# Three convolution units carried into the second window, and the squares of two norms on ScalarE

## The chip, the cores and the metric

One Trainium2 chip; the kernel runs the same program on 8 cores, one sequence of the batch on each, with no traffic between the cores. The time of a run is the device time of the slowest core in microseconds. The kernel before took 2884.83 us as the median of 3 runs (2880.77 to 2886.76).

## The reference, cut to what matters

One encoder block over x of shape (8, 4096, 1024). All products take bf16 operands in the kernel.

```
h = RMSNorm_pre(x);  u = h @ W_mix_in                  # 1024 -> 3072
y_conv = GroupRMSNorm(B * conv3(C * h_in))             # 512 channels, three column groups of u
y_att  = SubLN((softmax1 - lambda * softmax2) V)       # 4 heads, ALiBi, 4096 x 4096 scores, two maps a head
x = x + RMSNorm_post(concat(y_conv, y_att) @ W_mix_out)     # "norm 1" in the kernel
h = RMSNorm_pre(x)                                     # "norm 2"
g, v = split(dwconv3(h @ W_up))                        # 1024 -> 5632
x = x + RMSNorm_post((silu(g) * v) @ W_down)           # 2816 -> 1024, "norm 3"
```

## The kernel before, in words

Activations lie with channels on the 128 partitions and positions along the free side. A first stage makes the keys, values and queries for all 4096 positions. Then comes the long stage: 1408 attention *steps*. The positions are cut in 11 chunks of 384 (the last has 256). A chunk is handled in a *window* of 128 steps: 4 heads, 32 key blocks each. In a step TensorE makes two score products (`pe_qk`, L841), ScalarE takes their exponential (`act_exp`, L1092, or L1087 for a block on the diagonal, where VectorE adds the penalty first, L1172), and TensorE adds the six products with the values (`pe_pv`, L853). There are two pairs of PSUM banks for scores, so the scores of step g+2 wait for the exponential of step g (`pe_slot`).

TensorE fills each step with a few matmuls of *dense* products, a single list made by `window_products(c)` and laid over the steps by the class `Dense`. Every dense product is 8 matmuls (11 for D and E):

- H, C, B: one *convolution unit*. There are 36 units (4 channel groups x 9 pieces of 456 positions); each needs the three products, so 24 matmuls of up to 458 columns. Their results go to a DRAM scratch, `yc_s`, and are loaded again for a chunk as the tile `ycw` (`sp_ycw`).
- M: the mixing output of a chunk, 8 products that read `ycw` and the attention output.
- "1", "2", "3": the sums over channels of a norm's squares, which read the tile `sq`.
- G, U: the gate and up halves of the feed-forward layer, 22 pairs. D, E: the down product in two halves, 8 products each, the second added to the first by VectorE in `fb` (L1278).

Window 0 holds the convolution units. Window c handles attention of chunk c and the dense work of chunk c-1, with the last four G, U pairs, D's second half, E and "3" carried to the window behind. After the last window a *tail* holds the remaining products, at `TAIL_RATE` matmuls for each step number.

The order on every engine is fixed when the program is built. Each job of an engine is a generator that yields the step at which its next instruction is due; the engine's program walks the steps and lets all generators that are due emit. `due(kind, b, m)` is the step in which a dense product ends; `by(step, p)` is at latest the start of product p. A queue executes in order, so an instruction that waits holds everything behind it on its engine.

The parts that matter here: `pool_s1` and `pool_s3` make the squares of norms 1 and 3 on GpSimd (L669, L688); `act_s2` makes those of norm 2 on ScalarE (L1069). `act_norm` takes Ln (L1057) and Exp (L1059) of a norm's sum. For each pair j the gate and up results are copied out of PSUM by ScalarE (L1022), the gate is scaled by ScalarE (L1033) and gets its other two taps from VectorE (L1298, L1300), ScalarE takes the tanh at `due + LAG` (`act_t`, L1043), GpSimd multiplies gate and up (`pool_gu`, L734), and VectorE makes `at` (L1335), which the down product reads. The three buffers of a pair (`NGB`) come free when `at` is written.

Of the kernel before, what the change touches and what calls it, by code (L numbers as in the profile page):

```python
# [9 lines left out]
F32 = mybir.dt.float32  # L10
# [11 lines left out]
P_LQ1, P_LK1, P_LQ2, P_LK2 = 225, 289, 353, 417  # L22
P_GROW = 481
NPAR = 609

CB_ID, CB_OD, CB_B64 = 0, 128, 256
NCB = 384
# [18 lines left out]
def pack_params(g_mix_pre, conv_w, g_conv_out, lambda_q1, lambda_k1, lambda_q2, lambda_k2,  # L46
                g_subln, g_mix_post, g_ffn_pre, ffn_conv_w, ffn_conv_b, g_ffn_post):
# [23 lines left out]
def const_tables():  # L71
    cb = np.zeros((128, NCB), np.float32)
    cb[:, CB_ID:CB_ID + 128] = np.eye(128)
# [87 lines left out]
LAG = 5  # L161
TAIL_RATE = 7


def window_products(c):

    out = []
    if c == 0:
        for i in range(NCONV + 1):
            if i < NCONV:  # L170
                out += [("H", i, 0), ("C", i, 0)]
            if 0 < i < NCONV:
# [21 lines left out]
class Dense:  # L194


    def __init__(self, n_steps):
        self.prod, self.start, self.done, self.q = [], [], [], [0] * (n_steps + 1)
        for c in range(NCH):
            todo = window_products(c)  # L200
            turns = [(128 + 2, ("B", NCONV - 1, 0))] if c == 1 else []
            total = sum(UNITS[p[0]] for p in todo)
            pre = PRE if c == 0 else 0
            at, left, count, hold = 0, UNITS[todo[0][0]], 0, 128 + 12 if c == 1 else -1
            for s in range(-1 if c == 0 else 0, 128):
# [27 lines left out]
            assert at == len(todo) and not turns, (c, at, len(todo), turns)  # L233
# [45 lines left out]
def build_program():  # L279
# [7 lines left out]
    par_d = nc.dram_tensor("par", [128, NPAR], F32, kind="ExternalInput").ap()  # L287
    cb_d = nc.dram_tensor("cb", [128, NCB], BF16, kind="ExternalInput").ap()
# [44 lines left out]
    ch = [A.alloc(f"ch{i}", [128, 458], F32) for i in range(2)]  # L333
    hsb = [A.alloc(f"hsb{i}", [128, 458], F32) for i in range(2)]
# [16 lines left out]
    lt = A.alloc("lt", [128, 128], F32)  # L351

# [9 lines left out]
    A.off = OFF_C  # L362
    wd = [A.alloc(f"wd{i}", [128, 11, 128], BF16) for i in range(NWD)]
    ycw = A.alloc("ycw", [128, 4, CW], BF16)
# [67 lines left out]
    with ExitStack() as st:  # L432
# [3 lines left out]
        d_par, d_cb, d_tab, d_wout, d_wup, d_wdn = (S(x) for x in ("d_par", "d_cb", "d_tab", "d_wout", "d_wup", "d_wdn"))  # L436
# [24 lines left out]
        l_s1, a_s2, l_s3, l_m1, l_m3 = (S(x) for x in ("l_s1", "a_s2", "l_s3", "l_m1", "l_m3"))  # L461
# [80 lines left out]
        def sp_ycw(e):  # L542
            for b in range(NCH):
                n = chunk_n(b)
                if b == 0:
                    yield turn_of(NCONV - 1) + 4
                    for d in d_yo:
                        e.wait_ge(d, 16 * NCONV // 4)
                else:
                    yield due("M", b - 1, 7)  # L550
                    e.wait_ge(p_d, p_at("M", b - 1, 7))
                e.dma_start(out=ycw[:, :, 0:n], in_=yc_s[:, :, CW * b:CW * b + n]).then_inc(d_yw, 16)
# [53 lines left out]
        def sp_program(e):  # L606
# [3 lines left out]
            e.dma_start(out=par[:, :], in_=par_d).then_inc(d_par, 16)  # L610
            e.dma_start(out=tab[:, :], in_=tab_d).then_inc(d_tab, 16)
# [13 lines left out]
            for g in range(ST.n + 200):  # L625
# [35 lines left out]
        def pool_s1(e):  # L661
            for b in range(NCH):
                for m in range(8):
                    yield by(due("M", b, m) + 2, "1", b, 0)
                    n = chunk_n(b)
                    e.wait_ge(v_d, v_at("M", b, m))
                    if m == 0 and b > 1:
                        e.wait_ge(p_d, p_at("3", b - 2, 0))
                    e.tensor_tensor(sq[:, m, 0:n], mix[:, m, 0:n], mix[:, m, 0:n], op=ALU.mult).then_inc(l_s1, 1)  # L669

# [8 lines left out]

        def pool_s3(e):  # L680
            for b in range(NCH):
                for m in range(8):
                    yield by(max(due("E", b, m) + 1, due("2", b + 1, 0) + 1 if b + 1 < NCH else 0), "3", b, 0)
                    no = ffn_no(b)
                    e.wait_ge(v_d, v_at("E", b, m))
                    if m == 0:
                        e.wait_ge(p_d, p_at("2", b + 1, 0) if b + 1 < NCH else p_at("3", b - 1, 0))
# [790 lines left out]
```

## Time and profile before

| | |
|---|---|
| median of 3 runs | 2884.83 us (2880.77 to 2886.76) |
| the profiled execution's own time | 2880.31 us |
| its slowest core's span, core 1 | 2878.7 us (all cores 2865.4 to 2878.7) |
| granted TensorE clock, core 1 | 0.965 of full |
| PE busy | 2493.9 us, 87% |
| DVE busy | 1904.9 us, 66% |
| ACT busy | 1877.0 us, 65% |
| POOL busy | 820.4 us, 28% |

TensorE carries the kernel, and no other engine is near full over the whole span. What is above the span in the execution's own time is 1.6 us. The shares are means over stages with different limits: the first stage ends at 257 us, window 0 runs from 257 to 547 us, window 1 to 771 us, windows 2 to 10 to 2695 us, and the tail to the end.

### The profile page before, as it was taken

The numbers are of one execution on the slowest core, as the hardware profiler recorded it, in microseconds if no ns is written. First come the engines' busy times: TensorE is split into PE (matmuls) and PEld (weight loads), VectorE is DVE, ScalarE is ACT, GpSimd is POOL, SyncE is SP. The second block draws the span as 40 slices with busy tenths as digits, with TensorE's granted clock in tenths as the row PEclk, the third lists the DMA queues.
The fourth block names the chain that finished last, engine by engine and source line by source line (L and its number), as shares of the span: only waits on it lengthen the run. The fifth ranks groups of instructions, "written<-read, shape, count | busy, mean of one in ns | idle before, by whom it ended". The sixth has DMA issues, their size and how long they took to land.

```text
span 2878.7 us, 64198 instructions; the slowest of 8 cores (2865.4 to 2878.7 us)
## 1 busy us (share of the span) xinstructions
PE 2493.9 (87%) x19582; PEld 1592.1 (55%) x19582; DVE 1904.9 (66%) x3375; ACT 1877.0 (65%) x2792; POOL 820.4 (28%) x822
## 2 busy tenths in 40 slices
PE   5997988878888889988988998998898998988866
PEld 2443545445565566556655665665665665665544
DVE  3553555547667767767767767767867767768776
ACT  2433555648768768768767767777777777767442
POOL 1333333321133133133132132133133133133242
PEclk9998999989999999999999999999999999999998
DMA  6324433453244344344344344344344344354474
GB/s 163 102 74 69 87 73 85 88 126 105 77 144 135 99 144 138 97 144 130 104 143 127 104 143 122 110 146 128 108 145 129 108 145 128 103 156 140 128 210 143
DMA packets 212166, 349.00 MB, mean 121 GB/s; under 512 B 39776, under 2 KB 105056, under 8 KB 210784
## 3 DMA queue, kind: packets, MB, share of 16 engines
q1 hardware_dynamic: 208672, 319.21, 37.5%
q0 software_dynamic: 3168, 25.69, 5.4%
q8 instruction: 175, 2.87, 0.4%
q14 instruction: 151, 1.24, 0.2%
HBM read 324.36 MB, written 61.34 MB: 134 GB/s over the span
## 4 chain that ended last, share of the span: by engine, by line
PE 52%; DVE 23%; issue 11%; ACT 4%; DMA 4%; POOL 3%; DVEq 1%; SPq 0%; ACTq 0%; POOLq 0%
PE PS L910 10%; PE PS L853 10%; PE PS L841 10%; PE PS L922 6%; PE PS L884 4%; PE PS L897 3%; DVE u L1298 3%; DVE g L1298 2%; PE PS L796 2%; PE PS L798 2%; DVE u L1296 2%; DVE at L1335 2%; PE PS L792 2%; ACT pT L1092 2%; DVE fb L1375 1%
## 5 line engine op out<-in xcount | busy, mean ns | idle before, releaser
L1092 ACT ACTIVATE pT<-PS,tab 128x768 bf16<-128x768 f32 (+1 forms) x1280 | 1099.2, 878 | 238.8 <-PE PS L841 140.3
L910 PE MATMUL PS<-h,w 128*128 128x386 bf16 (+1 forms) x3872 | 781.7, 330 | 68.0 <-DVE fb L1278 28.6
L841 PE MATMUL PS<-qz,kT 128*128 128x384 bf16 (+1 forms) x2816 | 687.7, 327 | 162.4 <-ACT pT L1092 113.5
L853 PE MATMUL PS<-vt,pT 128*128 128x129 bf16 x8192 | 685.8, 222 | 27.3 <-DVE acc L1195 13.9
L853 PEld LDWEIGHTS PS<-vt,pT 128*128 128x128 bf16 x8192 | 576.5, 99 | 216.7 <-issue 51.1
L910 PEld LDWEIGHTS PS<-h,w 128*128 128x128 bf16 x3872 | 383.1, 100 | 330.9 <-issue 111.2
L734 POOL TENSOR_TENSOR u<-g,u 128x384 f32<-128x384 f32 (+1 forms) x242 | 257.3, 1063 | 926.8 <-DVE u L1300 922.2
L922 PE MATMUL PS<-at,wd 128*128 128x384 bf16 (+1 forms) x1936 | 383.0, 323 | 21.8 <-DVE fb L1275 10.5
L841 PEld LDWEIGHTS PS<-qz,kT 128*128 128x128 bf16 x2816 | 218.1, 99 | 219.4 <-issue 203.5
L922 PEld LDWEIGHTS PS<-at,wd 128*128 128x128 bf16 x1936 | 188.2, 98 | 145.1 <-issue 35.5
L1298 DVE SCALAR_TENSOR_TENSOR g<-rg,par,g 128x384 f32<-128x384 f32 (+1 forms) x242 | 177.4, 733 | 115.3 <-ACT g L1033 114.9
L884 PE MATMUL PS<-hT,w 128*128 128x458 bf16 (+3 forms) x864 | 200.1, 366 | 29.1 <-DVE yb L1264 19.8
L1022 ACT ACTIVATE rg<-PS 128x386 f32<-128x386 f32 (+1 forms) x242 | 116.0, 479 | 139.1 <-PE PS L910 101.4
L1300 DVE SCALAR_TENSOR_TENSOR g<-rg,par,g 128x384 f32<-128x384 f32 (+1 forms) x242 | 188.6, 779 | 26.4 <-DVE g L1298 1.4
L1335 DVE SCALAR_TENSOR_TENSOR at<-rg,u 128x384 bf16<-128x384 f32 (+1 forms) x242 | 143.6, 594 | 87.1 <-POOL u L734 61.7
L1087 ACT ACTIVATE pT<-dsc,gbd 128x768 bf16<-128x768 f32 (+1 forms) x128 | 117.4, 920 | 127.9 <-DVE dsc L1172 109.7
L1043 ACT ACTIVATE rg<-g 128x384 f32<-128x384 f32 (+1 forms) x242 | 124.0, 512 | 71.1 <-DVE g L1300 69.8
L1033 ACT ACTIVATE g<-rg,par 128x384 f32<-128x384 f32 (+1 forms) x242 | 167.6, 693 | 3.1 <-ACT rg L1022 0.4
L1298 DVE SCALAR_TENSOR_TENSOR u<-ru,par,u 128x384 f32<-128x384 f32 (+1 forms) x242 | 150.8, 623 | 26.0 <-DVE u L1296 0.9
L1300 DVE SCALAR_TENSOR_TENSOR u<-ru,par,u 128x384 f32<-128x384 f32 (+1 forms) x242 | 146.7, 606 | 26.3 <-DVE u L1298 1.4
L1172 DVE SCALAR_TENSOR_TENSOR dsc<-absd,PS 128x768 f32<-128x768 f32 (+1 forms) x128 | 119.1, 933 | 65.0 <-PE PS L841 60.8
L688 POOL TENSOR_TENSOR sq<-fb 128x384 bf16<-128x384 f32 (+1 forms) x88 | 74.7, 858 | 301.2 <-DVE fb L1278 215.5
(111 smaller groups left out, 2685.5 us busy)
## 6 DMA issues: line engine op xcount, KB each, us to landing
w<-wup_s SPq DMA_DIRECT2D x484, 256.0 KB, 2.8
wd<-wdn_s SPq DMA_DIRECT2D x176, 352.0 KB, 3.5
w<-wout_s SPq DMA_DIRECT2D x88, 256.0 KB, 2.9
xr<-xT SPq DMA_DIRECT2D x80, 192.0 KB, 3.7
x_s<-mix SPq DMA_DIRECT2D x40, 384.0 KB, 5.2
xt<-xT SPq DMA_DIRECT2D x7, 2048.0 KB, 10.2
xr<-x_s SPq DMA_DIRECT2D x72, 192.0 KB, 2.9
yT<-fb SPq DMA_DIRECT2D x36, 384.0 KB, 3.6
```

Source lines behind the costliest of these rows:

```text
L734: e.tensor_tensor(u0[i][:, 0:no], g0[i][:, 0:no], u0[i][:, 0:no], op=ALU.mult).then_inc(l_gu, 1)
L841: ins = e.matmul(ps[2 * (DN.pos[g] % 2) + m][:, 0:n], kT[h][:, kb * 128:(kb + 1) * 128], qz[f % 4][:, m, 0:n], start=True, stop=True)
L853: ins = e.matmul(ps[4 + m][:, 129 * s:129 * (s + 1)], pT[g % NPT][:, m, s * 128:(s + 1) * 128], vt[:, kb, h, 0:129], start=(ST.first[g] an ...
L884: ins = e.matmul(o[:, 0:wide], w8[3 * (fc % 2) + x][:, k, :], hT[:, k, lo:lo + wide], start=(k == 0), stop=(k == 7))
L910: ins = e.matmul(o[:, 0:nn], w8[r8 % NW8][:, k, :], h2[:, k, 0:nn], start=(k == 0), stop=(k == 7))
L922: ins = e.matmul(o[:, 0:no], wd[rd % NWD][:, k, :], at[:, j0 + k, 0:no], start=(k == 0), stop=(k == 10))
L1033: e.activation(g0[jj % NGB][:, 0:no], rg[jj % NGB][:, 1:1 + no], AF.Identity, bias=pcol(P_FB + j), scale=pcol(P_FW + j * 3 + 1)).then_inc( ...
L1043: e.activation(rg[jj % NGB][:, 0:no], g0[jj % NGB][:, 0:no], AF.Tanh, scale=0.5).then_inc(a_t, 1)
L1092: e.activation(pT[g % NPT][:, :, 0:n], sc_pair(g, n), AF.Exp, bias=tcol(col), scale=0.125).then_inc(a_ex, 1)
L1298: e.scalar_tensor_tensor(a[:, 0:no], r[:, 0:no], pcol(t), a[:, 0:no], op0=ALU.mult, op1=ALU.add).then_inc(v_t0, 1)
L1300: e.scalar_tensor_tensor(a[:, 0:no], r[:, 2:2 + no], pcol(t + 2), a[:, 0:no], op0=ALU.mult, op1=ALU.add).then_inc(v_t2, 1)
L1335: e.scalar_tensor_tensor(at[:, j, 0:no], rg[i][:, 0:no], 1.0, u0[i][:, 0:no], op0=ALU.add, op1=ALU.mult).then_inc(v_gt, 1)
```

## The change

Three things are changed at once.

*The plan.* `NCARRY = 3`: window 0 keeps 33 units, and the products of the last three units stand at the head of window 1. The pause of dense work in the first 12 steps of window 1 goes. In steps, counted from the start of window 1 (step 128): M of chunk 0 stood in steps 140 to 147 and now stands in 148 to 165; norm 1's sum ended in step 150, now 167; the first G starts in step 165, now 182. The pauses of 10 steps behind "1" and 5 steps behind "2" stay. The first `ycw` is loaded as soon as the last C product has been read, and waits for the first piece of each channel group alone; for this, `ycw` takes the place of the `hsb` buffers and the norm factors `rs` that of the `ch` buffers.

*The squares.* `pool_s1` and `pool_s3` become `act_s1` and `act_s3`, the same 176 tiles as `Square` activations, at the same due steps.

*The lags.* LAG goes from 5 to 7 steps (at latest one step before the third next gate product ends), `at` moves with it, `pool_gu` by one step, and TAIL_RATE from 7 to 5. Beside these, the four lambda vectors come in a tensor of their own instead of in `par`.

```diff
+LAG = 7
+TAIL_RATE = 5
+NCARRY = 3
...
+        for i in range(NCONV - NCARRY):
+            out += [("H", i, 0), ("C", i, 0)]
+            if i > 0:
                 out.append(("B", i - 1, 0))
...
+    if c == 1:
+        for i in range(NCONV - NCARRY, NCONV):
+            out += [("H", i, 0), ("C", i, 0), ("B", i - 1, 0)]
+        out.append(("B", NCONV - 1, 0))
...
-            at, left, count, hold = 0, UNITS[todo[0][0]], 0, 128 + 12 if c == 1 else -1
+            at, left, count, hold = 0, UNITS[todo[0][0]], 0, -1
...
+    def tanh_at(b, j):
+        jj = 22 * b + j + NGB
+        s = due("G", b, j) + LAG
+        return s if jj >= 22 * NCH else min(s, due("G", jj // 22, jj % 22) - 1)
...
-                    yield turn_of(NCONV - 1) + 4
-                    for d in d_yo:
-                        e.wait_ge(d, 16 * NCONV // 4)
+                    yield due("C", NCONV - 1, 0) + 2
+                    e.wait_ge(v_d, v_at("C", NCONV - 1, 0))
+                    for fc in range(4):
+                        e.wait_ge(d_yo[NCW * fc % 4], 16 * (NCW * fc // 4 + 1))
...
-                    yield min(due("U", b, j) + 3, at_by(b, j))
+                    yield min(due("U", b, j) + 4, tanh_at(b, j), at_by(b, j))
...
-                    e.tensor_tensor(sq[:, m, 0:no], fb[:, m, 0:no], fb[:, m, 0:no], op=ALU.mult).then_inc(l_s3, 1)
+        def act_s3(e):
+            for b in range(NCH):
+                for m in range(8):
+                    yield by(max(due("E", b, m) + 1, due("2", b + 1, 0) + 1 if b + 1 < NCH else 0), "3", b, 0)
+                    no = ffn_no(b)
+                    e.wait_ge(v_d, v_at("E", b, m))
+                    if m == 0:
+                        e.wait_ge(p_d, p_at("2", b + 1, 0) if b + 1 < NCH else p_at("3", b - 1, 0))
+                    e.activation(sq[:, m, 0:no], fb[:, m, 0:no], AF.Square).then_inc(a_s3, 1)
...
-            parts = [Feed(f(e)) for f in (act_h, act_s2, act_norm, act_t, act_mg, act_raw)]
+            parts = [Feed(f(e)) for f in (act_h, act_s1, act_s2, act_s3, act_norm, act_t, act_mg, act_raw)]
```

The first place is the DMA queue (SP) in window 1, around the first load of `ycw`, before and then after; `yo` are the convolution results on their way to `yc_s`, `w` the weights of the M products.

```order
L473 DMA yc_s<-yo_55_97 128x456
L522 DMA w_37_79<-wout_s 128x1024
L522 DMA w_38_80<-wout_s 128x1024
L522 DMA w_39_81<-wout_s 128x1024
L473 DMA yc_s<-yo_56_98 128x456
L496 DMA_TRANSPOSE yatt_74<-oy_70 128x128 x3
L473 DMA yc_s<-yo_57_99 128x456
L473 DMA yc_s<-yo_58_100 128x448
L552 DMA ycw_128<-yc_s 128x4x384
L522 DMA w_34_76<-wout_s 128x1024
```

```order
L494 DMA_TRANSPOSE yatt_74<-oy_70 128x128 x3
L554 DMA ycw_127<-yc_s 128x4x384
L471 DMA yc_s<-yo_55_97 128x456
L471 DMA yc_s<-yo_56_98 128x456
L520 DMA w_37_79<-wout_s 128x1024
L520 DMA w_38_80<-wout_s 128x1024
L520 DMA w_39_81<-wout_s 128x1024
L520 DMA w_34_76<-wout_s 128x1024
```

The load of `ycw` stood behind the last store of a convolution result and now stands ahead of the last four.

The second place is ScalarE's queue in window 5, around the Ln and Exp of norm 2 (L1057 and L1059 before, L1040 and L1042 after), before and then after; `sq<-fb` are squares of norm 3, `pT` the exponentials, one a step.

```order
L1092 ACTIVATE pT_17_59<-PS,tab_45 128x768
L1092 ACTIVATE pT_18_60<-PS,tab_45 128x768
L1057 ACTIVATE rs_92_134<-PS,sm_46 128x384
L1059 ACTIVATE rs_92_134<-rs_92_134 128x384
L1087 ACTIVATE pT_19_61<-dsc_23_65,gbd_48 128x768
L1087 ACTIVATE pT_20_62<-dsc_22_64,gbd_48 128x768
L1087 ACTIVATE pT_21_63<-dsc_23_65,gbd_48 128x768
```

```order
L1095 ACTIVATE pT_17_59<-PS,tab_45 128x768
L1095 ACTIVATE pT_18_60<-PS,tab_45 128x768
L1062 ACTIVATE sq_117<-fb_115 128x384 x3
L1040 ACTIVATE rs_83_125<-PS,sm_46 128x384
L1042 ACTIVATE rs_83_125<-rs_83_125 128x384
L1090 ACTIVATE pT_19_61<-dsc_23_65,gbd_48 128x768
L1090 ACTIVATE pT_20_62<-dsc_22_64,gbd_48 128x768
L1090 ACTIVATE pT_21_63<-dsc_23_65,gbd_48 128x768
L1062 ACTIVATE sq_117<-fb_115 128x384
L1095 ACTIVATE pT_17_59<-PS,tab_45 128x768
L1095 ACTIVATE pT_18_60<-PS,tab_45 128x768
L1062 ACTIVATE sq_117<-fb_115 128x384
```

Three squares of norm 3 now stand ahead of norm 2's Ln, and the other five one by one among the exponentials behind it.

## Rows read from the trace of the kernel before

**Rows 1.** Busy time by stretch: length, PE, PEld, DVE, ACT, POOL busy (instructions), PEclk, DMA share, GB/s.
```profile
257.00:547.00 290.00, 260.19 (x1851) 150.43 (x1852) 151.51 (x240) 158.45 (x194) 100.56 (x94) 0.97 0.42 78
547.00:602.00 55.00, 35.83 (x280) 22.98 (x279) 21.19 (x41) 24.05 (x29) 12.94 (x16) 0.84 0.56 112
602.00:631.00 29.00, 16.53 (x134) 11.14 (x133) 15.12 (x17) 17.20 (x26) 8.18 (x9) 0.82 0.72 182
631.00:771.00 140.00, 122.38 (x1046) 81.11 (x1045) 96.07 (x182) 109.70 (x164) 20.70 (x20) 0.96 0.32 90
771.00:2695.00 1924.00, 1722.88 (x14512) 1152.33 (x14510) 1377.48 (x2466) 1424.11 (x2106) 533.93 (x522) 0.98 0.43 127
2780.00:2840.00 60.00, 36.03 (x246) 24.98 (x246) 54.89 (x107) 24.64 (x61) 19.41 (x22) 0.88 0.54 162
```

**Rows 2.** Timeline, window 0, TensorE: start us, us, instructions.
```profile
443.60 0.49 PE L841 MATMUL PS<-qz,kT 128*128 128x384 bf16 x2
443.92 1.52 PE L884 MATMUL PS<-hT,w 128*128 128x458 bf16 x7
445.27 0.50 PE L853 MATMUL PS<-vt,pT 128*128 128x129 bf16 x6
445.62 0.49 PE L841 MATMUL PS<-qz,kT 128*128 128x384 bf16 x2
```

**Rows 3.** Timeline around the first load of ycw in window 1.
```profile
579.20 0.58 SPq L552 DMA_DIRECT2D ycw<-yc_s  x1
582.97 1.44 PE L897 MATMUL PS<-ycw,w 128*128 128x384 bf16 x4 [12.37 <-DMA ycw<-yc_s]
```

**Rows 4.** Timeline, TensorE in the M products of window 1, two steps' scores.
```profile
588.16 0.49 PE L841 MATMUL PS<-qz,kT 128*128 128x384 bf16 x2
590.12 0.49 PE L841 MATMUL PS<-qz,kT 128*128 128x384 bf16 x2
```

**Rows 5.** Waits in windows 2 to 10: us in total, times, longest.
```profile
PE PS L841 <- ACT pT L1092: 98.1, 82, 3.1
ACT pT L1087 <- DVE dsc L1172: 79.0, 63, 4.0
ACT rg L1043 <- DVE g L1300: 57.7, 57, 2.7
ACT sq L1069 <- DVE mix L1345: 44.3, 33, 3.1
```

**Rows 6.** Timeline in window 5, a tanh that waits and TensorE behind it.
```profile
1604.91 0.52 ACT L1043 ACTIVATE rg<-g 128x384 f32<-128x384 f32 x1 [2.39 <-DVE g L1300]
1606.96 0.80 PE L841 MATMUL PS<-qz,kT 128*128 128x384 bf16 x2 [2.57 <-ACT pT L1092]
```

**Rows 7.** Groups of windows 2 to 10: busy us, mean ns, idle before.
```profile
L1069 ACT ACTIVATE sq<-mix 128x384 bf16<-128x384 f32 x72 | 37.4, 520 | 44.7 <-DVE mix L1345 44.3
L1057 ACT ACT_TABLE_LOAD x18 | 23.1, 1283 | 10.1 <-PE PS L936 10.0
L1043 ACT ACT_TABLE_LOAD x18 | 23.1, 1283 | 0.3
L1363 DVE SCALAR_TENSOR_TENSOR h<-mix,par,rs 128x384 bf16<-128x384 f32 x72 | 49.3, 742 | 16.3 <-ACT rs L1059 15.8 <-DVE h L1358 0.5
```

**Rows 8.** Timeline in window 5 around norm 2.
```profile
1499.68 0.58 ACT L1057 ACTIVATE rs<-PS,sm 128x384 f32<-128x384 f32 x1 [0.95 <-PE PS L936]
1502.34 1.15 DVE L1363 SCALAR_TENSOR_TENSOR h<-mix,par,rs 128x384 bf16<-128x384 f32 x2 [0.18 <-DVE h L1358]
```

**Rows 9.** Timeline in window 5 around the last E product, as ScalarE, VectorE and TensorE saw it.
```profile
1532.97 0.51 ACT L1043 ACTIVATE rg<-g 128x384 f32<-128x384 f32 x1
1534.36 0.90 ACT L1092 ACTIVATE pT<-PS,tab 128x768 bf16<-128x768 f32 x1 [0.88 <-PE PS L853]
1537.48 0.55 DVE L1278 TENSOR_TENSOR fb<-PS,fb 128x384 f32<-128x384 f32 x1
1538.28 0.98 PE L910 MATMUL PS<-h,w 128*128 128x386 bf16 x5 [1.92 <-DVE fb L1278]
```

More of the change, by code:

```diff
@@ L21 @@
 P_CW, P_GCONV, P_FW, P_FB = 32, 44, 49, 181
[L22 to L27, printed above, removed]
+P_GROW = 225
+NPAR = 353
+CB_OD, CB_B64 = 0, 128
+NCB = 256
 CW = 384
@@ L160 @@
 CAP = 8
-LAG = 5
-TAIL_RATE = 7
+LAG = 7
+TAIL_RATE = 5
+NCARRY = 3
 def window_products(c):
@@ L232, in __init__ @@
                         left = UNITS[todo[at][0]] if at < len(todo) else 0
-            assert at == len(todo) and not turns, (c, at, len(todo), turns)
+            assert at == len(todo) , (c, at, len(todo))
         todo = window_products(NCH)
@@ L333, in build_program @@
     ch = [A.alloc(f"ch{i}", [128, 458], F32) for i in range(2)]
+    OFF_H = A.off
     hsb = [A.alloc(f"hsb{i}", [128, 458], F32) for i in range(2)]
@@ L362, in build_program @@
     A.off = OFF_C
+    rs = [A.alloc("rs12", [128, 388], F32), A.alloc("rs3", [128, 388], F32)]
+    rs.insert(0, rs[0])
+    assert A.off <= OFF_H
+    A.off = OFF_H
+    ycw = A.alloc("ycw", [128, 4, CW], BF16)
     wd = [A.alloc(f"wd{i}", [128, 11, 128], BF16) for i in range(NWD)]
-    ycw = A.alloc("ycw", [128, 4, CW], BF16)
     u0 += [A.alloc(f"u0{i}", [128, 388], F32) for i in (1, 2)]
@@ L610, in sp_program @@
             e.dma_start(out=par[:, :], in_=par_d).then_inc(d_par, 16)
+            e.dma_start(out=lam[:, :], in_=lam_d).then_inc(d_lam, 16)
             e.dma_start(out=tab[:, :], in_=tab_d).then_inc(d_tab, 16)
@@ L624, in sp_program @@
             parts = [Feed(f(e)) for f in (sp_qz, sp_ya, sp_yo, sp_ycw, sp_w8, sp_wd, sp_xr, sp_x1, sp_out)]
-            for g in range(ST.n + 200):
+            for g in range(ST.n + 260):
                 for f in parts:
@@ L659, in pool_conv_w @@
                 pool_wc(e, fc)
[L661 to L669, printed above, removed]
         def pool_m1(e):
@@ L678, in pool_m1 @@
                     e.tensor_tensor(mix[:, m, 0:n], mix[:, m, 0:n], rs[0][:, 0:n], op=ALU.mult).then_inc(l_m1, 1)
[L680 to L687, printed above, removed]
-                    e.tensor_tensor(sq[:, m, 0:no], fb[:, m, 0:no], fb[:, m, 0:no], op=ALU.mult).then_inc(l_s3, 1)
         def pool_m3(e):
@@ L760, in pool_program @@
             e.wait_ge(l_one, 2)
-            parts = [Feed(f(e)) for f in (pool_conv_w, pool_casts, pool_z, pool_ysq, pool_or, pool_s1, pool_m1, pool_s3, pool_gu, pool_m3)]
-            for g in range(ST.n + 200):
+            parts = [Feed(f(e)) for f in (pool_conv_w, pool_casts, pool_z, pool_ysq, pool_or, pool_m1, pool_gu, pool_m3)]
+            for g in range(ST.n + 260):
                 for f in parts:
@@ L1039, in act_t @@
                 for j in range(22):
-                    yield due("G", b, j) + LAG
+                    yield tanh_at(b, j)
                     jj = 22 * b + j
@@ L1059, in act_norm, with act_s1 @@
                 e.activation(r[:, 0:w], r[:, 0:w], AF.Exp, scale=-0.5).then_inc(a_nr, 1)
+        def act_s1(e):
+            for b in range(NCH):
+                for m in range(8):
+                    yield by(due("M", b, m) + 2, "1", b, 0)
+                    n = chunk_n(b)
+                    e.wait_ge(v_d, v_at("M", b, m))
+                    if m == 0 and b > 1:
+                        e.wait_ge(p_d, p_at("3", b - 2, 0))
+                    e.activation(sq[:, m, 0:n], mix[:, m, 0:n], AF.Square).then_inc(a_s1, 1)
+        def act_s3(e):
+            for b in range(NCH):
+                for m in range(8):
+                    yield by(max(due("E", b, m) + 1, due("2", b + 1, 0) + 1 if b + 1 < NCH else 0), "3", b, 0)
[4 more added lines that the diff above has]
+                    e.activation(sq[:, m, 0:no], fb[:, m, 0:no], AF.Square).then_inc(a_s3, 1)
         def act_s2(e):
@@ L1118, in act_program @@
             e.wait_ge(v_tab, 10)
-            for g in range(ST.n + 200):
+            for g in range(ST.n + 260):
                 if g < ST.n:
@@ L1327, in dve_at @@
                 for j in range(22):
-                    yield min(due("G", b, j) + LAG + 1, at_by(b, j))
+                    yield min(tanh_at(b, j) + 1, at_by(b, j))
                     jj = 22 * b + j
@@ L1410, in dve_program @@
             p = 0
-            for g in range(ST.n + 200):
+            for g in range(ST.n + 260):
                 if g + 2 < ST.n and ST.kind[g + 2] == "d":
@@ L1472 @@
             "w_kvq": w_kvq, "w_cv": w_cv, "w_out": w_out, "w_up": w_up, "w_dn": w_dn,
-            "par": par, "cb": cb, "tab": tab, "absd": absd,
+            "par": par, "lam": lam, "cb": cb, "tab": tab, "absd": absd,
         })
```

47 lines of the change are left out of this document (16 added, 31 removed).

## The prediction

> **What bounds the kernel now.** I read the busy time by stretch first [rows 1]. In windows 2 to 10 TensorE is busy for 1723 of 1924 us, ScalarE for 1424 and GpSimd for 534. TensorE is the bound there, and what is left to win is its idle time and the half-speed stretches behind it (the granted clock is 0.98). Windows 0 and 1 are worse: TensorE idles for 30 of the 290 us of window 0, and the first 84 us of window 1 (547 to 631, steps 128 to 164) hold 52 us of TensorE work at a granted clock of 0.82 to 0.84. In the tail between 2780 and 2840 us it is VectorE that is full (54.9 of 60 us), not TensorE (36.0).
>
> Second, the waits of windows 2 to 10 [rows 5]. TensorE waits 98.1 us for exponentials. ScalarE itself is not full, so an exponential is late because something ahead of it in ScalarE's queue waits: for VectorE's diagonal scores (79.0 us), for the gate's last tap ahead of a tanh (57.7 us), for the residual ahead of a square of norm 2 (44.3 us). These are 181 us of ScalarE's waiting behind 98.1 us of TensorE's, a ratio of 0.54. One place shows it whole [rows 6]: a tanh waits 2.39 us for VectorE, and the scores two steps on start 2.57 us late. The change touches exactly this queue, once for the better (tanh later) and once for the worse (16 squares more).
>
> The sum is made against the profiled execution, 2880.3 us; the median of the runs is 4.5 us above it.
>
> **Window 0.** Three units less are 72 matmuls. Seven convolution matmuls take from 443.92 to 445.27, 0.193 us each [rows 2], and TensorE is busy for 260 of 290 us there [rows 1], so they come off nearly in full: 72 x 0.193 = 13.9 us. Of the idle rest most stands at the starts of heads, where VectorE is late with diagonals and sums; fewer products a step don't lengthen it. I take -13.9; the ends are -10 (part of it turns into waiting) and -15.
>
> **Window 1.** It receives the 13.9 us of work and loses its pause. TensorE's share of a step without dense work is 0.67 us: two scores 0.32 and six value products 0.35 [rows 2]. A step with 8 matmuls of 384 columns lasts from 588.16 to 590.12, 1.96 us [rows 4], which leaves (1.96 - 0.67) / 8 = 0.161 us for each. By step range, after the change:
> - 128 to 147, 20 steps with 80 convolution matmuls: 13.4 + 15.4 = 28.8 us, and 8 us for the start of a head, as in window 0 (30 us of idle at four such starts). 37 us.
> - 148 to 167, M and norm 1's sum, 72 matmuls: 13.4 + 11.6 = 25.0, with 6 us for the head start at 160 and the last two group norms. 31 us.
> - 168 to 181, the two pauses. Their parallel before, steps 151 to 164, lasted 29 us (602 to 631), with TensorE busy for 16.5 [rows 1]; nothing in the change shortens the chain of norm 1, but a head no longer starts inside it. 26 us.
> - 182 to 255, 332 matmuls: 10 steps at 1.96, 64 steps at about 1.38 (3.85 matmuls a step; 0.67 + 0.62 for TensorE, and ScalarE about as much), and 13 us for two head starts, as the 140 us of steps 165 to 255 hold. 121 us.
>
> Together 215 us against 224 before [rows 1], so -9. What has gone is first the 12.37 us in which TensorE waited for `ycw` [rows 3]. That load was issued at 579.20, behind the last store of a convolution result, which it waited for. Now it is issued at step 146, ahead of the last stores, and two products (16 x 0.193 + 3 x 0.67 = 5.1 us) cover its landing, which took 3.8 us (579.20 to 582.97). The ends are -18 (the head starts cost less in a filled window) and 0 (the load is held up in the queue and the wait for it comes back in part).
>
> **Windows 2 to 10, what gets better.** The tanh is 2 steps later, about 3 us. 57 waits of at most 2.7 us are then over before it is reached. By the ratio of 0.54 their 57.7 us are worth 31 us of TensorE, 3.5 us a window; the ends are 0 and 57.7 / 9 = 6.4. GpSimd loses its squares, and VectorE feels it: the eight h operations behind norm 2 take 742 ns in the mean [rows 7], but a pair that runs with GpSimd at rest takes 1.15 us, 0.58 each [rows 8]. I count 0.5 us a window for it. GpSimd also no longer waits in `pool_s3` with a product of gate and up queued behind, so `at`, and behind it VectorE's other work, comes earlier; no row prices this alone, and I take 0.5 us a window between 0 and 1. In all -4.5 us a window, ends -8 and 0.
>
> **Windows 2 to 10, what gets worse.** 16 squares a window of 0.52 us [rows 7] are 8.3 us more in ScalarE's queue, to 166 of 214 us, which would fit if none had to wait. The nearest rows are the 8 squares of norm 2: 44.3 us of waiting, by the ratio 24 us of TensorE, 0.33 us a square.
> - Norm 1: the copies of M follow the products at once and TensorE's other work leaves ScalarE slack in these steps. 0.5 us a window, ends 0 and 8 x 0.33 = 2.7.
> - Norm 3, the three squares ahead of norm 2's Ln. They wait for the sum "2" as the Ln does, and then take 3 x 0.52 less their overlaps, 1.3 us. The Ln had been waiting 0.95 us for that sum [rows 8], so nothing hides them, and norm 2, h and the exponential behind all come 1.3 us later. 1.3 us.
> - Norm 3, the next four: 0.33 each and a little more, since the due step is only one behind the product. 1.6 us.
> - Norm 3, the last. It is due behind the exponential that ends at 1533.0, but its input is written only at 1538.03 by a VectorE that is busy with sums of a head [rows 9]. The exponential that started at 1534.36 would start at 1538.5, end at 1539.4, and its successor's scores at 1539.8 would let G go on there instead of at 1538.28. 1.5 us; TensorE was waiting for the same sum for 1.92 us, which hides the rest.
>
> Together +4.9 us a window. The ends are +2.6 (all eight of norm 3 at 0.33, norm 1 free) and +9 (the last costs its full 3.6 us and the middle ones over 1 us each). The balance is +0.4 a window, +4 us over nine. The two halves are of one size and I can't tell their sign apart, which makes this the widest term: -5 to +6 a window.
>
> The rule that speaks against the squares is about activation tables. In windows 2 to 10 the trace shows table loads of 1.283 us only ahead of a Ln and a tanh, 18 of each [rows 7]; the squares of norm 2 stand right behind an Exp of the norm and need none, and no square stands behind a tanh yet. The Trainium skill (ScalarE: Activation LUTs, Table sets: the hidden batching unit) says that a switch of set is paid by set and not by function, and that cheap functions stand in every set; by that sentence the new squares cost no load, and no run here shows it for Square. If it did not hold for Square, the load is the rival below.
>
> **Tail and start.** VectorE bounds the tail's feed-forward part, and its work is unchanged. At two places a square by GpSimd stood on the way to norm 3's sum, and ScalarE's is shorter; the order of the taps and the last operations changes a little with TAIL_RATE. I take -3, ends -8 and +3. The split of `par` adds one small DMA ahead of the first VectorE work: +0.5.
>
> **Sum.** 2880.3 - 13.9 - 9 + 4 - 3 + 0.5 = 2858.9. I predict 2859 us.
>
> **The rivals.**
> - *The tanh lag is worth more.* If the waits it removes cost TensorE nearly their full 57.7 us, the squares find the slack of a less disturbed queue (2.6 us a window), and the nine windows balance at -3 each: 2859 - 4 - 27 = 2828. For it: 82 waits for exponentials, spread over the window. Against: most tanh waits average 1.0 us, less than the slack of two score buffers.
> - *ScalarE's queue blocks (slower).* Every square of norm 3 holds the exponentials as the last one does, 9 us a window, and the lag gives back 4.5 less 1: +5.5 x 9 = 50, so 2855 + 50 = 2905. It decides from a balance of +3 us a window on, where the 25 us of windows 0 and 1 and the tail are used up. For it: the due step one behind the product, in a queue where 181 us are lost in this way. Against: the squares of norm 2, in the same queue, cost much less.
> - *Squares switch tables (slower).* About 6 loads of 1.283 us more a window, 7.7 us; by the ratio 4.2 us of TensorE a window, 37 us in all: 2896. The table sentence above speaks against it.
> - *The carried units don't pay.* The work leaves window 0, but in window 1 the conv units meet the head start and the wait for `ycw` comes back: window 1 at +5 instead of -9, 2873.
>
> **How the numbers follow.** The forecast with its own range of 2840 to 2878 gets 0.55, the better lag 0.15, the carried units that don't pay 0.12, the blocked queue 0.14, the tables 0.04. A measurement of this kernel tells 0.2%, 5.8 us, from no change. Faster is the first two, the fourth for two thirds, and the near end of the blocked queue: 0.79. Same is where the balance of the nine windows just eats the gain, 0.09. Slower is the rest, 0.12. The range from 2825 to 2890 leaves out the far end of the blocked queue and of the lag.
>
> **What would show it.** Window 1 ends near 749 us instead of 771, without a wait of M for `ycw`. The tanh's waits fall from 57.7 to under 15 us, and squares from `fb` wait in their place, the last of a window for about 4 us. The nine windows stay within 40 us of 1924. These windows keep their 36 table loads. I am wrong if the nine windows move by more than that, or if windows 0 and 1 together don't fall by 15 us.

## The result: slower by 2.2%

The changed kernel took 3052.22 us as the median of 5 runs (2941.86 to 3170.13), the kernel before 2886.76 us. Both medians hold executions in which one die ran at a lower clock, whatever the kernel, so the comparison uses the others alone: a ratio of 1.0216, 95% interval 1.0196 to 1.0236. The forecast was 2859 us, 0.75% faster. The sign is wrong.

The profiled execution took 2952.63 us. This is busy time by stretch on its slowest core, core 0 (length, PE, PEld, DVE, ACT, POOL busy, PEclk, DMA share, GB/s), for window 0, steps 128 to 181, the rest of window 1, windows 2 to 10, and the tail.

```profile
261.00:529.00 268.00, 243.32 (x1777) 142.25 (x1776) 139.72 (x225) 154.42 (x189) 93.09 (x88) 0.98 0.54 83
529.00:632.00 103.00, 81.87 (x615) 51.00 (x614) 51.58 (x95) 62.78 (x84) 24.20 (x24) 0.88 0.53 119
632.00:757.00 125.00, 110.09 (x917) 73.16 (x914) 87.19 (x159) 95.65 (x146) 20.89 (x19) 0.96 0.34 98
757.00:2761.00 2004.00, 1740.45 (x14519) 1158.84 (x14518) 1356.23 (x2467) 1474.79 (x2251) 412.89 (x378) 0.97 0.42 122
2761.00:2951.00 190.00, 126.56 (x840) 83.05 (x837) 125.37 (x249) 67.94 (x151) 46.07 (x52) 0.85 0.54 163
```

Against [rows 1] window 0 is 22 us shorter, window 1 has hardly moved, and windows 2 to 10 are 80 us longer with the same TensorE matmuls (14519 against 14512 in the profile). To keep the spread between cores out of it, the same stretches as the mean over all 8 cores, in us, for every kernel of this study; windows are bounded by their first exponential:

| kernel | window 0 | window 1 | windows 2 to 10 | tail | span |
|---|---|---|---|---|---|
| before | 288.7 | 226.6 | 1917.7 | 183.7 | 2871.6 |
| changed | 268.6 | 226.1 | 1991.9 | 189.2 | 2933.3 |
| squares of norm 3 alone | 288.3 | 228.7 | 2004.8 | 186.2 | 2963.8 |
| squares of norm 1 alone | 288.5 | 230.4 | 1920.7 | 184.4 | 2878.6 |
| lags alone | 288.8 | 233.0 | 1910.2 | 187.8 | 2875.7 |
| carried units alone | 268.5 | 221.0 | 1919.3 | 185.0 | 2848.6 |
| carried units, 88 extra squares that wait for nothing | 268.7 | 221.1 | 1925.4 | 185.2 | 2855.6 |
| norm 3's squares, due 3 steps later | 287.9 | 227.8 | 1914.4 | 183.2 | 2869.1 |
| norm 3's squares, Ln ahead of them | 287.6 | 229.4 | 2005.2 | 184.2 | 2962.5 |
| norm 3's squares, the last on GpSimd | 288.4 | 228.4 | 1973.4 | 185.6 | 2931.4 |
| changed, norm 3's squares 3 steps later | 268.0 | 227.0 | 1932.2 | 185.0 | 2868.4 |
| carried units and lags | 269.3 | 220.5 | 1914.7 | 188.7 | 2848.3 |
| carried units, lag in chunks 1 to 9 only | 269.1 | 221.2 | 1912.5 | 186.1 | 2844.3 |
| the same, late squares on ScalarE | 268.5 | 221.9 | 1926.7 | 182.9 | 2856.1 |

The first stage makes up the rest of the span; it is equally long in all of them to within 3 us. Each row is one execution, and in windows 2 to 10 its cores lie 8 to 21 us apart, so differences of these means under some 4 us say little by themselves.

The waits of windows 2 to 10 after the change (us in total, times, longest):

```profile
PE PS L824 <- ACT pT L1095: 169.2, 136, 4.4
ACT sq L1062 <- DVE fb L1281: 116.7, 45, 5.9
ACT rg L1005 <- DVE at L1338: 62.2, 43, 4.1
ACT sq L1072 <- DVE mix L1348: 45.7, 33, 3.5
```

TensorE's waits for exponentials have grown from 98.1 to 169.2 us [rows 5]. The tanh's waits (57.7 us before) are gone from the list. In their place stand 116.7 us for norm 3's squares and 62.2 us for gate copies that wait until `at` has freed their buffer.

How one of these waits acts can be read in window 5, at the place of [rows 9]. Before, TensorE issued the scores of the step, waited for the sum, and then went on with the gate product (L910) and the next scores:

```profile
1535.87 0.49 PE L841 MATMUL PS<-qz,kT 128*128 128x384 bf16 x2
1538.28 0.98 PE L910 MATMUL PS<-h,w 128*128 128x386 bf16 x5 [1.92 <-DVE fb L1278]
1539.43 0.49 PE L841 MATMUL PS<-qz,kT 128*128 128x384 bf16 x2
```

In the changed kernel, first ScalarE and VectorE around the last E sum, then TensorE. The scores at 1554.46 stand where those at 1535.87 stood.

```profile
1546.14 1.82 ACT L1095 ACTIVATE pT<-PS,tab 128x768 bf16<-128x768 f32 x2
1552.36 0.55 DVE L1281 TENSOR_TENSOR fb<-PS,fb 128x384 f32<-128x384 f32 x1
1552.99 0.52 ACT L1062 ACTIVATE sq<-fb 128x384 bf16<-128x384 f32 x1 [5.04 <-DVE fb L1281]
1553.42 0.89 ACT L1095 ACTIVATE pT<-PS,tab 128x768 bf16<-128x768 f32 x1
...
1549.27 0.49 PE L824 MATMUL PS<-qz,kT 128*128 128x384 bf16 x2
1554.46 0.80 PE L824 MATMUL PS<-qz,kT 128*128 128x384 bf16 x2 [3.54 <-ACT pT L1095]
1555.05 1.81 PE L893 MATMUL PS<-h,w 128*128 128x386 bf16 x5
1557.31 0.85 PE L824 MATMUL PS<-qz,kT 128*128 128x384 bf16 x2
1560.15 0.49 PE L824 MATMUL PS<-qz,kT 128*128 128x384 bf16 x2
```

The square stands at the head of ScalarE's queue for 5.04 us. The exponential behind it, whose scores had long been there, starts at 1553.42, and TensorE, which needs that score buffer, is idle for 3.54 us. That wait contains the wait for the sum, which was written at 1552.91, so the gate product waits no more; it starts at 1555.05, 2.1 us behind the sum, where it started 0.3 us behind it before. Then the granted clock drops: five matmuls last 1.81 us where five lasted 0.98 before [rows 9]. The same stretch, steps 684 to 711, holds exactly the same 362 TensorE instructions in both kernels. Before:

```profile
1495.20:1540.90 45.70, 41.46 (x362) 27.89 (x360) 29.62 (x53) 33.07 (x47) 9.68 (x11) 1.00 0.43 125
```

and after:

```profile
1504.00:1559.70 55.70, 45.78 (x362) 30.07 (x360) 29.90 (x59) 36.45 (x56) 3.85 (x4) 0.91 0.35 103
```

The nine windows lose 8.2 us each in the mean (74.2 / 9). These 28 of 128 steps alone lose 10 in this window, so elsewhere a little is won. It is here that all eight squares of norm 3 stand.

### The profile page after: what moved, and what is told of

Read it like the earlier page. It is cut to its first block, busy times and chain, and to the rows that moved or that the text cites. A ratio compares the mean times of both kernels' runs of the same rounds, so it can differ in the third digit from the quotient of the medians.

```text
span 2951.0 us, 64186 instructions; the slowest of 8 cores (2922.1 to 2951.0 us)
## 1 busy us (share of the span) xinstructions
PE 2513.9 (85%) x19564; PEld 1599.5 (54%) x19582; DVE 1877.2 (64%) x3374; ACT 1940.8 (66%) x2968; POOL 678.1 (23%) x646
## 4 chain that ended last, share of the span: by engine, by line
PE 46%; DVE 24%; issue 15%; ACT 7%; DMA 4%; POOL 1%; DVEq 1%; another core or an unknown queue 1%; ACTq 0%; SPq 0%; POOLq 0%
PE PS L824 9%; PE PS L836 9%; PE PS L893 8%; PE PS L905 6%; PE PS L867 4%; ACT pT L1095 3%; DVE g L1301 3%; DVE u L1301 3%; PE PS L880 3%; DVE at L1338 3%; DVE u L1299 2%; PE PS L779 2%; DVE fb L1378 2%; PE PS L775 2%; PE PS L781 2%
## 5 line engine op out<-in xcount | busy, mean ns | idle before, releaser
L905 PE MATMUL PS<-at,wd 128*128 128x384 bf16 (+1 forms) x1936 | 390.8, 328 | 34.0 <-ACT rg L1005 16.7
L1301 DVE SCALAR_TENSOR_TENSOR g<-rg,par,g 128x384 f32<-128x384 f32 (+1 forms) x242 | 177.5, 733 | 262.1 <-ACT g L1016 261.8
L1303 DVE SCALAR_TENSOR_TENSOR g<-rg,par,g 128x384 f32<-128x384 f32 (+1 forms) x242 | 170.6, 705 | 26.2 <-DVE g L1301 0.9
L1090 ACT ACTIVATE pT<-dsc,gbd 128x768 bf16<-128x768 f32 (+1 forms) x128 | 116.7, 918 | 102.6 <-DVE dsc L1175 94.8
L1301 DVE SCALAR_TENSOR_TENSOR u<-ru,par,u 128x384 f32<-128x384 f32 (+1 forms) x242 | 146.8, 607 | 25.6 <-DVE u L1299 0.5
L1338 DVE SCALAR_TENSOR_TENSOR at<-rg,u 128x384 bf16<-128x384 f32 (+1 forms) x242 | 150.0, 620 | 2.3 <-ACT rg L1026 2.0
L1062 ACT ACTIVATE sq<-fb 128x384 bf16<-128x384 f32 (+1 forms) x88 | 43.1, 510 | 162.8 <-DVE fb L1281 149.9
L671 POOL TENSOR_TENSOR mix<-mix,rs 128x384 f32<-128x384 f32 (+1 forms) x88 | 94.3, 1103 | 214.5 <-ACT rs L1042 214.5
```

The lines of the kernel that those rows point to most:

```text
L905: ins = e.matmul(o[:, 0:no], wd[rd % NWD][:, k, :], at[:, j0 + k, 0:no], start=(k == 0), stop=(k == 10))
L1301: e.scalar_tensor_tensor(a[:, 0:no], r[:, 0:no], pcol(t), a[:, 0:no], op0=ALU.mult, op1=ALU.add).then_inc(v_t0, 1)
L1303: e.scalar_tensor_tensor(a[:, 0:no], r[:, 2:2 + no], pcol(t + 2), a[:, 0:no], op0=ALU.mult, op1=ALU.add).then_inc(v_t2, 1)
L1338: e.scalar_tensor_tensor(at[:, j, 0:no], rg[i][:, 0:no], 1.0, u0[i][:, 0:no], op0=ALU.add, op1=ALU.mult).then_inc(v_gt, 1)
```

## The experiments

Theory Q: norm 3's squares wait for late E sums at the head of ScalarE's queue, and what costs is the exponentials held behind them. Rival W: ScalarE's added work as such costs. Rival L: the lags cost, through the gate copies that wait for `at`.

### The four parts, one at a time

Each starts from the kernel before. The edits of the first three are the lines of the diff that belong to them, for instance:

```diff
 # e1_s3
-            parts = [... pool_or, pool_s1, pool_m1, pool_s3, pool_gu, pool_m3)]
+            parts = [... pool_or, pool_s1, pool_m1, pool_gu, pool_m3)]
-            parts = [Feed(f(e)) for f in (act_h, act_s2, act_norm, act_t, act_mg, act_raw)]
+            parts = [Feed(f(e)) for f in (act_h, act_s2, act_s3, act_norm, act_t, act_mg, act_raw)]
```

> The kernel before with the squares of norm 3 alone on ScalarE. Theory Q (the squares of norm 3 wait in ScalarE's queue for late E sums and hold exponentials): windows 2 to 10 longer by 55 to 85 us, ratio 1.02 to 1.03, with waits of sq from fb of over 100 us on ScalarE. Rival L (the loss is the lags', whose later at lets the gate copies wait): within 10 us of before.

Measured: ratio 1.0305 (1.0281 to 1.0329), windows 2 to 10 longer by 87.1 us, both a little above what was expected. ScalarE's squares wait as in the changed kernel; this is their group in windows 2 to 10:

```profile
L1059 ACT ACTIVATE sq<-fb 128x384 bf16<-128x384 f32 x72 | 35.8, 519 | 125.7 <-DVE fb L1278 117.5 <-PE PS L926 8.1
```

36 us of work and 126 us of waiting. This part alone makes the loss, and rival L is out as its cause.

> The kernel before with the squares of norm 1 alone on ScalarE. Theory Q: 0 to +15 us, since M's copies follow at once and the stretch of M grew by 1 us a window in the changed kernel. Theory W (it is ScalarE's added work as such that costs): as much as the squares of norm 3 cost alone, since the work is the same 88 squares of 0.52 us.

Measured: ratio 1.0024 (1.0012 to 1.0037), windows 2 to 10 longer by 3.0 us. The same number of squares of the same length costs a thirtieth of norm 3's. That speaks against W: what differs is the place in the queue, and with it how long a square waits for its input.

> The kernel before with the lags alone (LAG 7, tanh and at later, GpSimd product by one step, TAIL_RATE 5). Theory Q: -10 to -35 us, the tanh waits of 57.7 us gone at the ratio of 0.54. Rival L: +20 us or more, as gate copies wait for at (62 us in the changed kernel, 4.3 before).

Measured: ratio 1.0001 (0.9990 to 1.0012). Neither expectation holds. Windows 2 to 10 are 7.5 us shorter, window 1 is 6.4 us and the tail 4.1 us longer. The waits over the whole span, before and then with the lags alone:

```profile
ACT rg L1043 <- DVE g L1300: 69.8, 67, 2.9
ACT rg L1022 <- DVE at L1335: 36.8, 21, 4.8
```

```profile
ACT rg L1027 <- DVE at L1340: 97.3, 59, 4.5
```

The later tanh no longer waits (its row is gone), but `at`, which moved with it, frees the gate buffer two steps later, and 60 of the 70 us come back at the copy three pairs on.

```diff
 # e5_carry: plan, early ycw and split par only
 LAG = 5
 TAIL_RATE = 7
+NCARRY = 3
...
-            turns = [(128 + 2, ("B", NCONV - 1, 0))] if c == 1 else []
```

> The kernel before with the carried units, the early ycw and the split of par alone. By the prediction -22 us (2859 less the other terms); by the changed kernel's trace -17 us at the end of window 1 less 3 us lost at the start: -13 to -18 us. Windows 2 to 10 within 5 us of before.

Measured: ratio 0.9911 (0.9894 to 0.9928), by which the kernel wins 26 us: 20.2 in window 0, 5.6 in window 1, and windows 2 to 10 within 2 us. That is more than either expectation (-22, and -13 to -18 us). The means of the spans say 23 us, as the tail and windows 2 to 10 are over 1 us longer each. The first M of the changed kernel shows one reason why window 1 can take in 14 us of work and not grow. Its DMA queue, VectorE and TensorE:

```profile
565.12 0.57 SPq L554 DMA_DIRECT2D ycw<-yc_s  x1
570.08 0.62 DVE L1267 TENSOR_TENSOR yb<-PS,zb 128x448 f32<-128x448 f32 x1 [0.29 <-PE PS L867]
...
570.15 0.32 PE L880 MATMUL PS<-ycw,w 128*128 128x384 bf16 x1 [0.38 <-DVE yb L1267]
```

The load is issued 5 us ahead of its first reader, which waits 0.38 us for a bank and no longer 12.37 us for the load [rows 3].

The four parts add up to +87 + 3 - 7.5 + 2 = +84 us for windows 2 to 10 against +74 together: beside the lags and the carried units the squares cost some 10 us less than alone. Which of the two does it is not shown.

### Work or waiting

```diff
 # e6_work, on e5_carry
+        def act_dummy(e):
+            for b in range(NCH):
+                for m in range(8):
+                    yield by(max(due("E", b, m) + 1, due("2", b + 1, 0) + 1 if b + 1 < NCH else 0), "3", b, 0)
+                    no = ffn_no(b)
+                    e.wait_ge(a_dm, 8 * b + m)
+                    e.activation(dmy[:, 0:min(no, 356)], absd[:, 0:min(no, 356)], AF.Square).then_inc(a_dm, 1)
```

> The kernel with the carried units alone (0.991 of before), and on ScalarE 88 extra squares of 356 columns at exactly the places where norm 3's squares would stand, which read a constant table and wait for nothing; GpSimd still makes the real ones. It does more work than the reference needs. Theory Q (the waiting costs, not the work): at most 20 us over the carried kernel, 0.991 to 0.998 of before. Theory W (ScalarE's added work costs): 50 us or more over it, 1.008 or higher.

Measured: ratio 0.9954 (0.9934 to 0.9973), 0.43% over the kernel with the carried units, and 6.1 us more in windows 2 to 10. So the work itself costs 6 us in these windows, of 87, and by the ratio 12 us in the whole time. (The wait in the edit is for the square before it and is over when it is reached: the group idles 2.6 us in all.)

```profile
L1072 ACT ACTIVATE dmy<-absd 128x356 bf16<-128x356 f32 (+1 forms) x88 | 43.0, 488 | 2.6
```

```diff
 # e7_late, on e1_s3
-                    yield by(max(due("E", b, m) + 1, due("2", b + 1, 0) + 1 if b + 1 < NCH else 0), "3", b, 0)
+                    yield by(max(due("E", b, m) + 4, due("2", b + 1, 0) + 2 if b + 1 < NCH else 0), "3", b, 0)
```

> The kernel before with norm 3's squares on ScalarE, due 3 steps later (at latest at the start of the sum 3), and one step later for those behind norm 2's sum. Theory Q: the waits for E sums go, most of the 3.05% goes: ratio 1.00 to 1.012. Theory W: 1.025 to 1.03 as with the early due steps. The last square has little room before the sum and may still wait.

Measured: ratio 0.9998 (0.9986 to 1.0011), windows 2 to 10 at 1914.4 us against 2004.8 with the early due steps and 1917.7 before. The same 88 squares on the same engine, with their due steps one to three later, cost nothing in sum. This does not contradict the 6 us of the extra squares: there GpSimd still made the real ones, and here it is relieved of them. No run separates the two. Their group in windows 2 to 10, and the stretch of steps 684 to 711:

```profile
L1059 ACT ACTIVATE sq<-fb 128x384 bf16<-128x384 f32 x72 | 36.3, 517 | 6.7 <-DVE fb L1278 6.7
```

```profile
1499.60:1544.70 45.10, 41.65 (x366) 28.19 (x364) 28.20 (x55) 36.16 (x55) 3.08 (x4) 1.00 0.43 127
```

The waiting falls from 125.7 to 6.7 us, the stretch takes 45.1 us, and the granted clock stays at 1.00. Between them the two runs decide for Q: the work at the early places without the wait costs 6 us, the work without the early places nothing, and both together 87.

### Which squares

```diff
 # e8_norm_first, on e1_s3
-            parts = [Feed(f(e)) for f in (act_h, act_s2, act_s3, act_norm, act_t, act_mg, act_raw)]
+            parts = [Feed(f(e)) for f in (act_h, act_s2, act_norm, act_s3, act_t, act_mg, act_raw)]
```

> The kernel before with norm 3's squares on ScalarE, and norm 2's Ln and Exp ahead of the three squares in the queue. The prediction priced these three at 1.3 us a window: ratio falls from 1.0305 by 0.004. If the cost sits in the later five, less than 0.002.

Measured: ratio 1.0344 (1.0243 to 1.0445), windows 2 to 10 at 2005.2 us, 0.4 us from before the swap. The interval of the ratio is too wide to tell 0.004, so this rests on the means. The order of the three squares and norm 2's Ln doesn't matter. The three stay ahead of the same exponential either way, so this doesn't say that they are free; it says that their price isn't norm 2's delay.

```diff
 # e9_last_pool, on e1_s3
+        def pool_s3(e):            # m = 7 alone
...
-                            e.wait_ge(a_s3, 8 * b + m + 1)
+                            e.wait_ge(a_s3, 7 * b + m + 1) if m < 7 else e.wait_ge(l_s3, b + 1)
```

> The kernel before with norm 3's first seven squares on ScalarE and the last on GpSimd as before. The prediction priced the last at 1.5 us a window (0.5%): ratio 1.025. If the last one holds the queue for its whole 4.5 us wait, 3.6 us and a clock drop, 5 us a window: ratio 1.015 or lower.

Measured: ratio 1.0225 (1.0202 to 1.0248), windows 2 to 10 at 1973.4 us. The last square alone costs 31.4 us, 3.5 a window, between the two prices that were expected, and the other seven the remaining 55.7 us, 6.2 a window. Here the last square takes its share with all that its stall brings, the slower clock included. In this kernel ScalarE's squares still wait:

```profile
ACT sq L1068 <- DVE fb L1287: 75.2, 36, 5.0
```

The traces say where in a window the time goes. These are means over the 8 cores and windows 2 to 10, from the exponential of one step to that of another, in us. "Lost clock" is the length times one minus the granted clock, so it bounds from above what the slower clock can cost there:

| steps of the window | before | norm 3's squares alone | the last on GpSimd |
|---|---|---|---|
| 44 to 56 | 18.3, lost 0.0 | 20.5, lost 0.3 | 20.7, lost 0.5 |
| 56 to 68 | 17.5, lost 0.0 | 21.6, lost 0.8 | 21.6, lost 0.8 |
| 68 to 80, the last square | 25.6, lost 1.5 | 28.9, lost 3.6 | 25.3, lost 1.3 |

The other steps of a window differ by less than 0.3 us. The last square's place gets 3.6 us shorter when it goes back to GpSimd, of which up to 2.3 us are lost clock; the stall itself is then some 1.3 us. The first seven cost 6.5 us in the two stretches above, of which at most 1.3 us are lost clock.

### Put together

> The changed kernel with norm 3's squares, still on ScalarE, due 3 steps later (and one more behind norm 2's sum). Theory Q: the loss of 2.16% turns into the gain of the carried units less what norm 1's squares and the added work cost: ratio 0.990 to 0.998. If the lags and the squares block each other whatever the due step, above 1.005.

The edit is that of e7_late on the changed kernel. Measured: ratio 0.9972 (0.9959 to 0.9986). The two later due steps turn the 2.16% loss into a gain of 0.3%. It doesn't reach the 0.9911 of the carried units alone; windows 2 to 10 are 17.5 us longer than with carried units and lags alone, 3 us of which norm 1's squares cost by themselves.

```diff
 # e11_best_pool: the squares on GpSimd, and
 LAG = 7
-TAIL_RATE = 5
+TAIL_RATE = 7
...
-        s = due("G", b, j) + LAG
+        s = due("G", b, j) + (LAG if 0 < b < NCH - 1 else 5)
...
-                    yield min(due("U", b, j) + 4, tanh_at(b, j), at_by(b, j))
+                    yield min(due("U", b, j) + (4 if 0 < b < NCH - 1 else 3), tanh_at(b, j), at_by(b, j))
```

> Carried units, all squares back on GpSimd, the longer lag only for chunks 1 to 9, TAIL_RATE 7 as before. The lags alone won 11 us in windows 2 to 10 and lost 13 us in window 1 and 3 us in the tail; if these parts are separate, this kernel takes 25.6 us of the carried units and about 10 of the lag: ratio 0.986 to 0.989. If the window 1 loss comes from elsewhere, 0.991.

Measured: 2855.03 us median, ratio 0.9892 (0.9867 to 0.9917), the fastest of the study. Against the carried units alone (0.9894 to 0.9928) the intervals overlap, so the lag's share of it is not shown; the windows' means point to 7 us.

> As e11_best_pool, with norm 3's squares on ScalarE at the late due steps. Theory Q: within 0.3% of e11_best_pool, either way.

The edits of e11_best_pool and e7_late together. Measured: ratio 0.9924 (0.9894 to 0.9955). Windows 2 to 10 are 14.2 us longer than in e11_best_pool, which is more than expected, while the tail is 3 us shorter. With the old lag the late squares were free (e7_late), with the longer one they cost 14 us (this kernel, and e10_after_late less norm 1's squares). TensorE does not wait longer for exponentials in windows 2 to 10 (91.4 us against 90.1 in e11_best_pool), nor do the gate copies wait longer for `at` (66.9 us against 70.9), so the two don't add up there. Two thirds of the loss, 1.1 of 1.6 us a window, lie between steps 68 and 80, around the last E sum. In window 5 of core 4 this is GpSimd, VectorE and TensorE there, e11_best_pool first:

```profile
1520.07 1.06 POOL L737 TENSOR_TENSOR u<-g,u 128x384 f32<-128x384 f32 x1
1517.98 0.23 DVE L1220 TENSOR_SCALAR rz<-rz,sm 128x3 f32<-128x3 f32 x1
1519.39 0.98 PE L913 MATMUL PS<-h,w 128*128 128x386 bf16 x5 [1.19 <-DVE fb L1281]
```

```profile
1522.37 1.00 POOL L727 TENSOR_TENSOR u<-g,u 128x384 f32<-128x384 f32 x1 [9.47 <-DVE u L1303]
1522.44 0.96 DVE L1220 TENSOR_SCALAR rz<-rz,sm 128x3 f32<-128x3 f32 x1
1524.58 1.70 PE L903 MATMUL PS<-h,w 128*128 128x386 bf16 x5 [2.02 <-DVE fb L1281]
```

While GpSimd made the squares, its product of gate and up stood behind the last one and ran after the sum. Freed of them it runs earlier, beside a small operation of VectorE on the way to the sum (L1220), which then takes 0.96 us and not 0.23. The sum comes 0.8 us later, TensorE waits 2.05 us for it and not 1.26 (means over all cores and the nine windows), and in the 4 us behind, the granted clock is below 0.9 in 27 of 72 places against 1. This is read from the traces and no run tests it; the last third stays open.

> The changed kernel with all squares back on GpSimd, so the carried units and the lags as they are. Parts alone gave -25.6 and 0 us: ratio 0.991, and the squares' share of the changed kernel is then 3.05% in this setting as well. If the carried units need the old lag in window 1, 0.995 or higher.

The changed kernel with all squares on GpSimd. Measured: 2858.61 us median, ratio 0.9899 (0.9839 to 0.9960). The carried units keep their worth beside the lags, and it is the squares that separate this kernel from the changed one: 77.2 us in windows 2 to 10.

## Why the prediction was wrong

Point by point, against the means over the cores.

- **Window 0**: forecast -13.9, measured -20.1. Right in kind, a third too small. TensorE's busy time fell by 16.9 us, and its idle time by 5, from 30 to 25 [rows 1], which I had held constant: perhaps because VectorE catches up sooner behind a head's start with fewer products a step, which no run shows.
- **Window 1**: forecast -9, measured -0.5 in the changed kernel, -5.6 with the carried units alone. The wait for `ycw` went as forecast. The lags took back what was won (+6.4 alone). The window's end moved to 757 us on the profiled core, not to the 749 of the forecast.
- **Lags in windows 2 to 10**: forecast -4.5 a window with GpSimd's relief, of which -3.5 for the tanh; measured -0.8 for the lags. The tanh waits went, as forecast. What I didn't follow was the buffer behind them: `at` frees the gate copy's buffer, so moving it later makes another instruction of the same queue wait. I wrote down the wait that goes and not what is late next.
- **GpSimd's relief of VectorE**: the h operations fell from 742 [rows 7] to 614 ns, as forecast. What this bought is not shown: norm 2 came later, and the operations waited 25.6 us for its factor where they had waited 15.8 [rows 7]. This is the group in windows 2 to 10 of the changed kernel:

```profile
L1366 DVE SCALAR_TENSOR_TENSOR h<-mix,par,rs 128x384 bf16<-128x384 f32 x72 | 39.8, 614 | 25.6 <-ACT rs L1042 25.6
```

- **Norm 1's squares**: forecast +0.5 a window, measured +0.3.
- **Norm 3's squares**: forecast +4.4 a window, measured +9.7. This is the step that failed, and it is the whole of the sign. Its mechanism was in the text, and the last square was even located; its size was off in two ways. The last one was priced at 1.5 us, because TensorE was waiting for the same sum anyway; it cost 3.5. The hiding was right: the wait for the scores covers the wait for the sum, and with norm 3's squares alone the gate product behind it starts 2.1 us later behind the exponential of step 68, in the mean of the nine windows and all cores. What was put at nothing is the half-speed stretch behind the stall: in the 4 us behind, the granted clock is below 0.9 in 67 of 72 places against 8 of 72 before, and up to 2.3 of the 3.6 us at this place are lost clock. The first seven were priced at 2.9 together, four of them after norm 2's squares at 0.33 each; they cost 6.2. Norm 2's squares are due 4 steps behind the sum of norm 1, one a step, and in windows 3 and 5 of the profiled core only two of the eight wait in earnest, for 3.0 and about 1.1 us. Norm 3's are due one step behind their product, ahead of VectorE's sum, and with norm 3's squares alone six of the eight wait in window 5 of core 1, for 1.2 to 5.0 us. So norm 2's squares are not the nearest case they seemed to be.
- **Table loads**: none were added. Windows 2 to 10 hold 18 and 18 as before [rows 7]:

```profile
L1040 ACT ACT_TABLE_LOAD x18 | 23.1, 1283 | 10.9 <-PE PS L919 10.8
L1026 ACT ACT_TABLE_LOAD x18 | 23.1, 1283 | 0.3
```

 Squares now stand behind a tanh with no load between. The Trainium skill says that cheap functions appear in every table set (ScalarE: Activation LUTs, Table sets: the hidden batching unit). By the trace that holds here for Square too: 144 more of them in these windows brought no load.
- **Tail**: forecast -3, measured +5.5, of which the lags and TAIL_RATE alone make +4.1. What costs the rest is not shown.

The slower rival, "ScalarE's queue blocks", is what happened. It was given 0.14 and 50 us; the nine windows cost 74. Its price of 9 us a window for the squares was near the measured 9.7, but not every square holds the exponentials as the last one does (3.5 us, the others 0.9 each), and the lags gave back 0.8 and not 3.5. The forecast had named a move of the nine windows by more than 40 us as its sign of being wrong. The forecast's balance of +0.4 a window was the difference of two terms of one size, and I had worked out neither to better than a factor of two. The wider range of this term, -5 to +6 a window, did not hold the measured +8.2, and the upper end of +9 for the squares alone lay below the measured +9.7 of norm 3's squares.

## What to carry to other kernels

Before work is moved to another in-order queue, read for each moved instruction when its input is written and when the queue would reach it: squares of 0.52 us cost TensorE 1.2 us each, the last of a window 3.5 us, because the queue reached them before their input was written, and nothing when they were placed one to three steps later. Price the place, not the work, and add the granted clock's drop to any stall of a few us. When a wait is removed by moving an instruction later, look up which buffer that instruction frees.

## What the runs showed of the hardware

After TensorE's 3.54 us of idleness the matmuls ran at about half their rate: the 10 us around it were granted 0.66 of the clock (a mean of its two levels, 2.4 and 1.2 GHz), while the stretch of the same 362 instructions without the stall was granted 1.00. Shorter waits were seldom followed by it: ahead of the product behind the last E sum TensorE waited 2.04 us in the mean before the change, and the granted clock of the next 4 us was below 0.9 in 8 of 72 places; in e11_best_pool it waited 1.26 us, and the clock was lower in 1 of 72.

```profile
1550.00:1560.00 10.00, 6.46 (x35) 3.72 (x34) 7.31 (x19) 5.01 (x9) 1.84 (x2) 0.66 0.17 56
```

An h operation of VectorE with two inputs from SBUF (128x384) took 609 ns in the mean where it ran beside no GpSimd instruction and 927 ns where it overlapped one (336 and 240 of them in windows 2 to 10 of the kernel before, all cores; up to 1.19 us). With no squares on GpSimd none of the 576 overlapped, and the mean was 614 ns.

ScalarE squares in 519 ns the 128x384 tile that took GpSimd 882 ns in windows 2 to 10. At the early places the faster engine was the wrong one for it.
